# Where the softmax sum is inverted, and how projected rows are buffered, in a two-mixer decoder layer

## What was changed

Three things are changed. At a FIN of B0 and A, VectorE only forms the sums; a new step FINL on ScalarE turns the denominators into exp(-ln(den)), and a new step FINY, one piece later, does VectorE's multiplications and the gate. The rows `qkv` become one buffer `qf` for q and a ring of three, `kvf`, for k and v; the rotation on GpSimd is done for k as soon as the k and v rows are there and for q after it, four operations each, and the eviction of a tile's first q piece waits until the tile before is packed. The sample rows are stored by one DMA and not by 16. The diff, without the declarations of semaphores:

```diff
--- before.py
+++ after.py
@@ -175,6 +175,9 @@
                 kv_user[kt["kv"]] = st["u"]
             un["last_u"] = st["u"]
             put(i + len(blocks) + 1, 0.5, op="FIN", t=t, un=un)
+            if t["kind"] == "main" and g["name"] in ("B0", "A"):
+                put(i + len(blocks) + 1, 2.5, op="FINL", t=t, un=un)
+                put(i + len(blocks) + 2, 0.7, op="FINY", t=t, un=un)
             t["qk_end"] = i + len(blocks) - 1
             cur = i + 4
             i = cur
@@ -342,7 +345,8 @@
 
         R6 = nxt()
         xT = [sb(f"xT{i}", [128, 16, 128], BF16, R6 + 4096 * i) for i in range(4)]
-        qkv = [sb(f"qkv{i}", [128, 1280], F32, nxt()) for i in range(2)]
+        qf = sb("qf", [128, 1024], F32, nxt())
+        kvf = [sb(f"kvf{i}", [128, 512], F32, nxt()) for i in range(3)]
         rt = [sb(f"rt{i}", [128, 18, 2, 8], F32, nxt()) for i in range(2)]
         R7 = nxt()
         qkb = sb("qkb", [128, 1152], BF16, nxt())
@@ -422,8 +426,8 @@
             g = t["g"]
             if st["op"] == "R":
                 st["store"] = NSAMP if t["kind"] == "samp" else int(t["kind"] == "main" and t["col0"] >= CH - g["pst_rows"])
-                n_st[t["n"] % 2] += st["store"]
-                t["stored"] = n_st[t["n"] % 2]
+                n_st[t["n"] % 3] += st["store"] > 0
+                t["stored"] = n_st[t["n"] % 3]
             elif st["op"] == "CL":
                 n_cb[st["slot"]] += 1
                 st["cb"] = n_cb[st["slot"]]
@@ -737,6 +741,12 @@
                     if c >= 2:
                         e.wait_ge(cp_done, c - 1)
                     e.activation(out=PTc[c % 2][:, 0:w], in_=p_cu[:, 0:w], func=AF.Exp, scale=SCALE).then_inc(c_exped, 1)
+                elif op == "FINL":
+                    un = st["un"]
+                    e.wait_ge(r_den, un["fs"])
+                    e.activation(out=dsum[:], in_=dsum[:], func=AF.Ln).then_inc(r_ln, 1)
+                    e.wait_ge(r_ln, un["fs"])
+                    e.activation(out=dsum[:], in_=dsum[:], func=AF.Exp, scale=-1.0).then_inc(r_rec, 1)
                 elif op == "FIN" and g["name"] == "B2" and t["kind"] == "main":
                     e.wait_ge(pv_done, st["un"]["last_u"] + 1)
                     e.activation(out=accN[:, :, sl(t["col0"], 128, t["cstep"])], in_=p_ot[:].rearrange("p (a b) -> p a b", a=4),
@@ -793,15 +803,18 @@
                     if st["what"] == "kv":
                         if t["first"]:
                             e.wait_ge(bias_in[g["gi"]], 32)
-                        if n >= 2:
-                            e.wait_ge(packed, n - 1)
-                            if tiles[n - 2]["stored"]:
-                                e.wait_ge(stored[n % 2], 16 * tiles[n - 2]["stored"])
+                        if n >= 3:
+                            e.wait_ge(packed, n - 2)
+                            if tiles[n - 3]["stored"]:
+                                e.wait_ge(stored[n % 3], 16 * tiles[n - 3]["stored"])
                         bias = biasKV[g["gi"] % 2][:, 0:st["w"]]
                     else:
                         q0 = 512 if g["name"] == "B1" else st["c0"]
                         bias = biasQ[:, q0:q0 + 512]
-                    e.tensor_tensor(out=qkv[n % 2][:, st["c0"]:st["c0"] + st["w"]], in0=p_acc[st["bank"]][:, 0:st["w"]], in1=bias,
+                        if st["c0"] == 0 and n:
+                            e.wait_ge(packed, n)
+                    dst = kvf[n % 3][:, 0:st["w"]] if st["what"] == "kv" else qf[:, st["c0"]:st["c0"] + st["w"]]
+                    e.tensor_tensor(out=dst, in0=p_acc[st["bank"]][:, 0:st["w"]], in1=bias,
                                     op=ALU.add).then_inc(acc_free[st["bank"]], 1)
                 elif op == "T" and st["j0"] is None:
                     e.wait_ge(tr_full, st["use"] + 1)
@@ -836,6 +849,8 @@
                     op_.then_inc(c_fin, 1)
                 elif op == "FIN":
                     dve_finish(e, st["un"])
+                elif op == "FINY":
+                    dve_gate(e, st["un"])
                 elif op == "SFIN":
                     N, D = (sampNA, sampDA) if g["isA"] else (sampNB, sampDB)
                     z = zTsA if g["isA"] else zTsB
@@ -898,19 +913,23 @@
                 e.wait_ge(y_done, un["y"] - 1)
             if g["isA"]:
                 e.tensor_tensor(out=ds3, in0=d3, in1=sink, op=ALU.add).then_inc(r_den, 1)
-                e.wait_ge(r_den, un["fs"])
-                e.reciprocal(out=dsum[:], in_=dsum[:]).then_inc(r_rec, 1)
-                e.wait_ge(r_rec, un["fs"])
-                e.tensor_tensor(out=nsum[:], in0=p_ot[:], in1=dsum[:], op=ALU.mult).then_inc(fin_dve, 1)
-                e.wait_ge(fin_dve, un["fd"])
             else:
                 if un["fs"] == 1:
                     e.wait_ge(fin_dve, un["fd"] - 1)
                 e.tensor_tensor(out=ds3, in0=d3, in1=accD[:, :, cols], op=ALU.add).then_inc(r_den, 1)
                 e.tensor_tensor(out=n3, in0=o3, in1=accN[:, :, cols], op=ALU.add).then_inc(fin_dve, 1)
-                e.wait_ge(r_den, un["fs"])
-                e.reciprocal(out=dsum[:], in_=dsum[:]).then_inc(r_rec, 1)
-                e.wait_ge(r_rec, un["fs"])
+
+        def dve_gate(e, un):
+
+            t = un["t"]
+            g, hf = t["g"], un["hf"]
+            cols = sl(t["col0"], 128, t["cstep"])
+            n3 = nsum[:].rearrange("p (a b) -> p a b", a=4)
+            e.wait_ge(r_rec, un["fs"])
+            if g["isA"]:
+                e.tensor_tensor(out=nsum[:], in0=p_ot[:], in1=dsum[:], op=ALU.mult).then_inc(fin_dve, 1)
+                e.wait_ge(fin_dve, un["fd"])
+            else:
                 e.wait_ge(fin_dve, un["fd"])
                 e.tensor_tensor(out=nsum[:], in0=nsum[:], in1=dsum[:], op=ALU.mult).then_inc(r_num, 1)
                 e.wait_ge(r_num, un["fs"])
@@ -1012,30 +1031,44 @@
                     e.dma_start(out=b, in_=ck_d[g["name"]][st["s"]]).then_inc(cb_in[st["slot"]], 16)
                 elif op == "R":
                     nq, nk = g["nq"], g["nk"]
-                    q = qkv[n % 2]
-                    r0 = 0 if t["full"] else nq
-                    nh = (nq + nk - r0) // 64
-                    X = q[:, r0:nq + nk].rearrange("p (h d) -> p h d", d=64)[:, :, 0:16].rearrange("p h (a b) -> p h a b", a=2)
-                    cosb = cs_sb[:, t["ti"], 0:8].unsqueeze(1).unsqueeze(1).to_broadcast([128, nh, 2, 8])
-                    sinb = cs_sb[:, t["ti"], 8:16].unsqueeze(1).unsqueeze(1).to_broadcast([128, nh, 2, 8])
-                    c_, s_ = rt[0][:, 0:nh], rt[1][:, 0:nh]
+                    kv, nh, nhk = kvf[n % 3], nq // 64, nk // 64
                     if n == 0:
                         e.wait_ge(cs_in, 16)
-                    e.wait_ge(acc_free[t["p"][-1]["bank"]], t["p"][-1]["use"] + 1)
-                    for p_ in t["p"][:-1]:
-                        e.wait_ge(acc_free[p_["bank"]], p_["use"] + 1)
-                    e.tensor_tensor(out=c_, in0=X, in1=cosb, op=ALU.mult).then_inc(roped, 1)
-                    e.tensor_tensor(out=s_, in0=X, in1=sinb, op=ALU.mult).then_inc(roped, 1)
-                    e.wait_ge(roped, 4 * n + 2)
-                    e.tensor_tensor(out=X[:, :, 0, :], in0=c_[:, :, 0, :], in1=s_[:, :, 1, :], op=ALU.subtract).then_inc(roped, 1)
-                    e.tensor_tensor(out=X[:, :, 1, :], in0=c_[:, :, 1, :], in1=s_[:, :, 0, :], op=ALU.add).then_inc(roped, 1)
-                    e.wait_ge(roped, 4 * n + 4)
                     if n:
                         e.wait_ge(tr_full, tr_last[n - 1] + 1)
-                    e.tensor_copy(out=qkb[:, r0:nq + nk], in_=q[:, r0:nq + nk])
+                    e.wait_ge(acc_free[t["p"][0]["bank"]], t["p"][0]["use"] + 1)
+                    rope(e, t, kv[:, 0:nk], 0, nhk)
+                    if t["full"]:
+                        for p_ in t["p"][1:]:
+                            e.wait_ge(acc_free[p_["bank"]], p_["use"] + 1)
+                        rope(e, t, qf[:, 0:nq], nhk, nh)
+                        e.wait_ge(roped, t["roped"])
+                        e.tensor_copy(out=qkb[:, 0:nq], in_=qf[:, 0:nq])
+                    else:
+                        e.wait_ge(roped, t["roped"])
+                    e.tensor_copy(out=qkb[:, nq:nq + nk], in_=kv[:, 0:nk])
                     if t["kv_before"] is not None:
                         e.wait_ge(pv_done, t["kv_before"] + 1)
-                    e.tensor_copy(out=vt[:, t["kv"], 0:nk], in_=q[:, nq + nk:nq + 2 * nk]).then_inc(packed, 1)
+                    e.tensor_copy(out=vt[:, t["kv"], 0:nk], in_=kv[:, nk:2 * nk]).then_inc(packed, 1)
+
+        n_rope = 0
+        for t in tiles:
+            t["k_roped"] = n_rope + 4
+            n_rope += 8 if t["full"] else 4
+            t["roped"] = n_rope
+
+        def rope(e, t, rows, h0, nh):
+
+            X = rows.rearrange("p (h d) -> p h d", d=64)[:, :, 0:16].rearrange("p h (a b) -> p h a b", a=2)
```

(28 more changed lines are left out.)

## What the kernel has to compute

```python
h = x @ w_in + b_in                      # q, k, v of A and of B0, B1, B2; gates z_a, z_b, g_a, g_b
q, k = _rope(q, pos), _rope(k, pos)      # rotates the first 16 of each 64 columns
states = k and v rows of the window      # outputs, for prompt and samples
# A: window 128, 16 q heads on 2 kv heads, a learned sink in the denominator
p = exp(s - m);  den = sum(p) + exp(sink - m);  o_a = (p / den) @ v
# B: three groups (window, dilation) = (128,1), (512,4), (2048,16), combined by their denominators
o_b = (N_B2 + N_B1 + N_B0) / (D_B2 + D_B1 + D_B0)
y_a = o_a * silu(z_a);  y_b = o_b * silu(z_b)
m = sigmoid(g_a) * (y_a @ w_br_a) + sigmoid(g_b) * (y_b @ w_br_b)
x = LayerNorm(alpha * x + m @ w_out)
```

## The kernel as it stood

| what | value |
|---|---|
| time, median of 3 runs | 2293.57 us (2293.32 to 2294.78) |
| the profiled execution's own time | 2296.8 us |
| its span, slowest core (core 3) | 2295.2 us |
| mean granted TensorE clock of that core | 0.939 |
| busy over the span: PE, PEld, DVE, ACT, POOL | 85%, 44%, 39%, 26%, 25% |

### One profiled run, no edit

One profiled execution on the slowest core, in us unless ns is written; L12 is line 12 of the kernel. 1 busy time (PEld: TensorE's weight loads), 2 busy tenths in 40 slices (PEclk: granted clock), 3 DMA queues, 4 the chain that ended last, 5 costly groups with the idle time before them and its releaser, 6 DMA issues.

```text
span 2295.2 us, 37060 instructions; the slowest of 8 cores (2249.0 to 2295.2 us)
## 1 busy us (share of the span) xinstructions
PE 1955.7 (85%) x13702; PEld 1011.6 (44%) x13702; DVE 899.7 (39%) x1372; ACT 599.7 (26%) x840; POOL 563.0 (25%) x848
## 2 busy tenths in 40 slices
PE   2899979986878876888888649999999999959996
PEld 0344434434444444555555414545454454424442
DVE  0344535542545552666665621111111111105754
ACT  0233322222333322544445511111111111101211
POOL 2444445431222222111121001111111111102433
PEclk9999989997988888999999869999999999979998
DMA  7998799789876478554443574544445331592731
GB/s 139 151 159 156 141 159 153 134 142 200 146 163 134 97 150 171 145 148 128 127 128 113 129 240 95 118 94 90 106 92 120 94 64 40 99 283 95 275 116 74
DMA packets 75006, 310.29 MB, mean 135 GB/s; under 512 B 22224, under 2 KB 34896, under 8 KB 63440
## 3 DMA queue, kind: packets, MB, share of 16 engines
q0 software_dynamic: 29664, 122.48, 33.0%
q10 hardware_dynamic: 3584, 89.27, 14.6%
q1 hardware_dynamic: 41584, 96.18, 12.5%
HBM read 385.92 MB, written 133.69 MB: 226 GB/s over the span
## 4 chain that ended last, share of the span: by engine, by line
PE 63%; DMA 14%; DVE 9%; issue 5%; POOL 3%; ACT 3%; SPq 1%; DVEq 0%; POOLq 0%; ACTq 0%
PE p_acc L505 16%; PE p_ga L620 10%; PE p_gb L625 10%; PE p_o L656 9%; DMA cbk<-ck_b 6%; PE p_ma L634 5%; PE p_acc L518 5%; DVE dsum L902 3%; PE p_mb L639 2%; DMA pst_b<-qkv 2%; PE p_ot L561 2%; DMA mT<-m_s 2%; DVE dsum L912 2%; DMA maskt<-masks 2%; PE p_tr L531 1%
## 5 line engine op out<-in xcount | busy, mean ns | idle before, releaser
L505 PE MATMUL p_acc<-w,xT 128*128 128x512 bf16 (+1 forms) x2800 | 665.8, 385 | 69.1 <-DMA maskt<-masks 44.1
L505 PEld LDWEIGHTS p_acc<-w,xT 128*128 128x128 bf16 x2800 | 264.8, 101 | 354.4 <-issue 142.3
L948 DVE TENSOR_TENSOR tA<-p_ma,sa 128x512 f32<-128x512 f32 (+1 forms) x80 | 48.9, 612 | 566.5 <-PE p_ma L634 540.7
L656 PE MATMUL p_o<-wo,mT 128*128 128x512 bf16 x1088 | 237.1, 381 | 31.1 <-DMA mT<-m_s 30.1
L620 PE MATMUL p_ga<-xg,wch 128*128 128x512 bf16 (+1 forms) x1280 | 249.8, 348 | 0.0
L625 PE MATMUL p_gb<-xg,wch 128*128 128x512 bf16 (+1 forms) x1280 | 248.4, 347 | 0.0
L733 ACT ACTIVATE PT<-p_st 128x1024 bf16<-128x1024 f32 x165 | 169.0, 1024 | 255.9 <-PE p_st L545 149.7
L1056 POOL TENSOR_TENSOR mo<-tA,tB 128x512 bf16<-128x512 f32 (+1 forms) x80 | 88.1, 1101 | 596.5 <-DVE tB L951 596.5
L518 PE MATMUL p_acc<-xT,w 128*128 128x128 bf16 x3264 | 215.0, 228 | 13.5 <-DVE qkv L804 13.5
L518 PEld LDWEIGHTS p_acc<-xT,w 128*128 128x128 bf16 x3264 | 199.7, 103 | 28.5 <-issue 26.6
L1027 POOL TENSOR_TENSOR rt<-qkv,cs_sb 128x192 f32<-128x192 f32 (+3 forms) x90 | 53.0, 589 | 596.0 <-DVE qkv L804 595.4
(11 more groups left out here) (105 smaller groups left out, 2006.4 us busy)
## 6 DMA issues: line engine op xcount, KB each, us to landing
sst_b<-cache_b ACTq DMA_DIRECT2D x64, 1020.0 KB, 7.8
xT<-xt POOLq DMA_DIRECT2D x73, 512.0 KB, 7.6
wch<-wch POOLq DMA_DIRECT2D x16, 1408.0 KB, 13.8
hs<-xo SPq DMA_DIRECT2D x17, 1024.0 KB, 8.7
y<-hs SPq DMA_DIRECT2D x17, 1024.0 KB, 4.2
cbk<-ck_b POOLq DMA_DIRECT2D x16, 1024.0 KB, 12.7
sst_b<-cache_b ACTq DMA_DIRECT2D x16, 1008.0 KB, 8.3
xs<-xT SPq DMA_DIRECT2D x17, 512.0 KB, 8.6
```

The lines of the kernel that those rows point to most:

```text
L505: mm = e.matmul(p_acc[st["bank"]][:, 0:st["w"]], lhsT=xT[n % 4][:, k, :], rhs=wslot[st["slot"]][:, k, 0:st["w"]], start=(k == 0), stop=(k ...
L656: mm = e.matmul(po[b][:], lhsT=mT[n % 2][:, k, tl * 128:(tl + 1) * 128], rhs=wo[cg][:, k, :], start=(k == 0), stop=(k == 15))
```

## Timing with the edit

The edit saved 1.3% of the run time.

The kernel after takes 2265.2 us (median; 2263.73 to 2269.05), the kernel before 2293.45 us beside it. The ratio is 0.9868, with a 95% interval of 0.9847 to 0.9888: 28 us less.

What follows compares the result with a forecast made beforehand. The prediction took TensorE (85% busy) to bound the kernel, idle about 74 of 400 us in A. Store 16 us, A's other waits 29 and B0 8, less 5 of costs, gave net 48 us: 2246 us, range 2220 to 2280.

Steps and rivals of the forecast that it cites:

- The reciprocals in A: Last attention group, A: about half of 58 us of TensorE's other waits, 29 us, returns once VectorE drops the 3.35 us reciprocal.
- The reciprocals in B0: Group B0: 16 such reciprocals leave VectorE, but the group waits mostly for cache loads, so only 8 us won.
- Two cheap passes on ScalarE and no new table loads: Each unit: both passes replacing the reciprocal take at most 2 us; few table loads added if Ln shares Exp's table.
- My strongest way to a slower kernel: ScalarE, 48 units: Ln and Exp table loads, 2.56 us each unit, delay exponentials by 1 us beyond the saving; near 2310 us.
- The store: Sample rows' store: a third buffer and one issue replacing sixteen take an eviction's wait off TensorE's path, about 16 us won.
- The costs: Split rotation on GpSimd, single q buffer delaying an eviction, and ScalarE waiting in order for the sum: about 5 us lost.

## Review

### Why the prediction was right in direction and range, and where it was off

I forecast 48 us less, to 2246 us, within 2220 to 2280; the kernel became 28 us faster, 2265.2 us. The main cause of the outcome is that the reciprocals of the softmax sums left VectorE: with that part alone the kernel took 2249.4 us against 2289.3 us beside it (ratio 0.983), while the new row buffers and the single store alone made it slower (ratio 1.003). That the total fell within the range is partly luck: A and B0 gave 45 us where I had 37, the store gave nothing where I had 16, and the costs elsewhere were 24 us where I had 5.

- **The reciprocals in A, forecast at 29 us: the right mechanism, the number partly by luck.** The argument was that evictions, masks and then GpSimd's packing queue behind a 3.35 us reciprocal on VectorE, and that about half of 58 us of TensorE's waits would come back. With the reciprocals' move alone, A took 368.9 us instead of 401.3, 32 us less, and TensorE's waits for the packing (24.1 us) and, at the z pieces, for VectorE's evictions (13.5 us) were gone; with the buffers and the store alone they stayed. But of these 32 us only 20.5 were idle time, where I had 29; the other 11.9 came from TensorE's matmuls, which I had left out: they ran at a granted clock of 0.96 instead of 0.92 on average over the stretch (means of the cores; 1.00 is the 2.4 GHz level), with fewer waits between them.
- **The reciprocals in B0, forecast at 8 us: too small.** They brought 13 us alone and 11 with the rest. I took B0 for a stage that waits mostly for cache loads and is nearly deaf to VectorE, and that was a misreading: between its first and last sum TensorE waited 11.9 us for cache keys, but 26.1 us for VectorE's sums over the samples (the larger wait for cache keys, 26.7 us, lay ahead of its first sum). With the reciprocals moved alone the wait for these sums was 10.4 to 11.2 us on every core, against 23.1 to 28.0 before. On the mean of the cores 7.1 of the 11 us were idle time and 3.8 matmul time.
- **Two cheap passes on ScalarE and no new table loads: right.** Ln and Exp took 0.63 us each, well under the bound of 1 us, and there are 101 table loads before and after. My strongest way to a slower kernel, two more loads in each of 48 units, did not happen. Its price was also added up wrongly: 48 units of 1 us, less the 16 us of the store, end near 2326 us and not 2310.
- **The later division is half of the win in A and, with the reciprocal on VectorE, a loss in B0.** I had not separated it from the move to ScalarE. With VectorE's reciprocal merely moved to the later step, A took 380.0 us against 397.0, but B0 305.9 against 295.8, since the reciprocal then stood ahead of the copy of the transposed keys; moving it on to ScalarE brought 12.9 us in A and 22.6 us in B0. The 3.35 us instruction cost something in both places, to different victims.
- **The store, forecast at 16 us: this step failed.** That a third buffer and one issue in place of sixteen take the wait for it off the path was right, and it was worth nothing. The 17.1 us wait for the store covered another: the gate weights of A were loading in the same 60 us. With the buffers and the single store alone, the wait for the store was gone, TensorE waited 18.8 us for the weights, and the stretch took 69.5 us against 66.9. Transfers set that stretch (DMA engines 87% busy before). When the kernel's own background copies were kept out of it, the weights landed in 14.1 us instead of 51.2 and the stretch took 47.2 us instead of 73.6: 22 us of the whole by the ratios (0.9773 against 0.9868).
- **The costs, forecast at 5 us: too small, and one was not seen.** I named the split rotation, the single q buffer and ScalarE's waits. I did not price one line of the diff: GpSimd's wait for the transposes moved from behind the rotation to ahead of it. GpSimd also issues the loads of x tiles and cache keys, in order. B1 grew from 157.6 to 164.5 us. With this wait alone put back the kernel is at a ratio of 0.983 to before, instead of 0.987: about 8 us. The profiled executions differ most ahead of B1, by 11.6 us, and by 2.4 us in it (they are of different batches, so these need not add up to the 8). TensorE then waited 51.2 us for cache keys instead of 57.6, and no longer the 7.7 us that its transposes had waited for the packing (means of the cores); it had no wait for x tiles in either kernel. The buffers measured alone contained this wait too. With it put back, buffers, store and reciprocals together stand where the reciprocals stand alone, at 0.983, so that even then the buffers and the store won nothing.
- **Given back at the end.** The stretch from A's last sum to the output projection grew by 5 us with the reciprocals alone and 9 us with all; in it the wait for the reloaded rows of y grew from 25.0 to 29.4 and 31.9 us (means of the cores). Attention ends sooner and the loads behind it have less time to hide in; that this is the cause was only argued, no run tested it.

The sum as measured, on the mean of the cores: A -34, B0 -11, the seam between B0 and A +7, B1 and the stretch behind it +8, the gates +9, together -21 us, and -28 us in the time, which the slowest core sets; in the profiled executions the cores' spans lie within 19 us after the change and within 46 us before.

### What to carry to other kernels

A long instruction in an in-order engine is paid by whatever queues behind it, so look first for an engine with room, and check that its tables are already there; a later place on the same engine won 17 us in one stage here and lost 10 in another. Before counting a removed wait as a gain, ask which transfer was running underneath it: here, with the DMA engines 87% busy, the next load took over the wait, and the cure was to move the traffic that nobody waited for. And read a diff for waits that merely change places on an engine which also issues loads.

### What the runs showed of the hardware

- The reciprocal of 128x512 fp32 takes 3.35 us on VectorE where an addition of the same shape takes 0.69 us. That is a factor of 4.9. The Trainium skill (VectorE: DVE Perf Modes, section on the 8-slice pipeline, the fixed hardware budget) has it that reciprocal runs as an iterative divide with a repeat count of 8; it gives no time for it, and no run here shows the single steps.
- Keeping the background copies out of one seam let eight weight loads of 512 KB land 3.6 times sooner on the slowest cores (14.1 us against 51.2 at the median; over all cores 10.9 to 15.6 us against 36.5 to 51.2) and was worth 1% of the kernel. TensorE's idle time in the seam went from 24.4 us to 1.1 us and its granted clock from 0.82 to 0.97 on the mean of the cores.
- With fewer waits the granted clock was higher: in A 0.96 instead of 0.92 on the mean of the cores, where idle time fell by 21.3 us and the matmuls' time by 12.9 us. In B0 it was hardly so, 0.91 instead of 0.90, with 7.1 and 3.8 us. The slowest core before and the slowest core after are two different cores, and compared with each other they would have put 15.7 us down to the clock in B0.
- Ln and Exp share a table: 101 table loads before and after, and none ahead of the 48 exponentials that follow a Ln.
